# Keys left unnormalised in the gated DeltaNet prepass, their norm divided out beside them, with weight splits, loads and identity matmuls placed anew

**Trace summary.** One profiled execution on the slowest core, in us unless ns is written; L12 is line 12 of the kernel. 1 busy time (PEld: TensorE's weight loads), 2 busy tenths in 40 slices (PEclk: granted clock), 3 DMA queues, 4 the chain that ended last, 5 costly groups with the idle time before them and its releaser, 6 DMA issues.

```text
span 752.3 us, 11068 instructions; the slowest of 8 cores (744.4 to 752.3 us)
## 1 busy us (share of the span) xinstructions
PE 705.8 (94%) x3982; PEld 595.9 (79%) x3982; DVE 486.8 (65%) x764; ACT 306.0 (41%) x730; POOL 133.2 (18%) x126
## 2 busy tenths in 40 slices
PE   8999899999999999999899999889799799999894
PEld 6888778788888888888788888778687687787783
DVE  5956476866866776629789888585254445455465
ACT  1024535844834866412321321344244444554440
POOL 0111111520520432230000002200100000322042
PEclk9999999999999999999999999899799999999998
DMA  8916431571471464886343344976469888693301
GB/s 223 303 41 158 147 98 42 146 174 46 135 172 58 121 153 79 236 232 185 129 113 112 98 131 123 241 227 201 62 113 275 204 197 216 158 236 91 140 1 56
DMA packets 92651, 110.48 MB, mean 147 GB/s; under 512 B 32404, under 2 KB 64404, under 8 KB 91412
## 3 DMA queue, kind: packets, MB, share of 16 engines
q1 hardware_dynamic: 92084, 106.09, 53.2%
q10 hardware_dynamic: 512, 3.67, 1.6%
HBM read 73.43 MB, written 36.31 MB: 146 GB/s over the span
## 4 chain that ended last, share of the span: by engine, by line
PE 57%; DMA 13%; DVE 13%; issue 5%; ACT 4%; SPq 3%; POOL 3%; POOLq 0%; DVEq 0%; ACTq 0%
PE bank L901 31%; PE bank L888 5%; PE bank L941 4%; DVE inv_tmp L1596 3%; DVE inv_X L1600 3%; DMA dram_k_hi<-ring 2%; DMA chain_vb<-dram_g_vb 2%; POOL w_lo L1063 2%; DMA dram_k_lo<-ring 2%; PE bank L926 2%; PE bank L968 2%; DMA dram_g_XT<-inv_N 2%; PE bank L803 2%; PE bank L851 2%; DMA x_raw<-in_xT 2%
## 5 line engine op out<-in xcount | busy, mean ns | idle before, releaser
L901 PE MATMUL bank<-x_hi,w_hi 128*128 128x512 f32 (+2 forms) x608 | 231.7, 381 | 7.3 <-DVE w_lo L1607 3.6
L901 PE MATMUL bank<-x_hi,w_lo 128*128 128x512 f32 (+2 forms) x608 | 225.5, 371 | 0.0
L901 PE MATMUL bank<-x_lo,w_hi 128*128 128x512 f32 (+2 forms) x608 | 225.1, 370 | 0.0
L901 PEld LDWEIGHTS bank<-x_hi,w_hi 128*128 128x128 f32 x608 | 116.2, 191 | 26.4 <-DVE w_lo L1607 4.1
L901 PEld LDWEIGHTS bank<-x_hi,w_lo 128*128 128x128 f32 x608 | 116.0, 191 | 19.8
L901 PEld LDWEIGHTS bank<-x_lo,w_hi 128*128 128x128 f32 x608 | 116.2, 191 | 17.6
L1536 DVE SCALAR_TENSOR_TENSOR conv_acc<-conv_u,constants,conv_acc 128x512 f32<-128x512 f32 (+1 forms) x108 | 88.1, 816 | 33.6 <-ACT conv_acc L1233 30.9
L1398 ACT ACTIVATE att_p<-bank,constants 128x256 f32<-128x256 f32 (+1 forms) x128 | 59.1, 467 | 57.7 <-PE bank L927 48.1
L941 PE MATMUL bank<-att_p,att_v 128*128 128x256 f32 (+1 forms) x256 | 77.1, 384 | 0.0
L1625 DVE TENSOR_REDUCE constants<-bank 128x1 f32<-128x512 f32 x48 | 32.8, 689 | 42.1 <-PE bank L851 41.6
L1596 DVE TENSOR_TENSOR inv_tmp<-inv_N,inv_X 128x63 f32<-128x63 f32 (+31 forms) x63 | 55.5, 882 | 2.9 <-DVE ring L1507 0.2
(11 more groups left out here) (184 smaller groups left out, 1096.1 us busy)
## 6 DMA issues: line engine op xcount, KB each, us to landing
w_raw<-in_w SPq DMA_DIRECT2D x31, 512.0 KB, 4.2
x_raw<-in_xT SPq DMA_DIRECT2D x14, 512.0 KB, 10.2
dram_k_hi<-ring SPq DMA_DIRECT2D x16, 256.0 KB, 6.1
dram_k_lo<-ring SPq DMA_DIRECT2D x16, 256.0 KB, 6.2
dram_g_vb<-conv_vb SPq DMA_DIRECT2D x16, 256.0 KB, 3.1
conv_grow<-dram_gates SPq DMA_DIRECT2D x16, 256.0 KB, 4.6
dram_g_kend<-conv_kend SPq DMA_DIRECT2D x16, 256.0 KB, 3.9
dram_g_kT<-conv_kT SPq DMA_DIRECT2D x16, 256.0 KB, 3.2
```

What stands on the lines that cost most here:

```text
L901: mm = pe.matmul(banks[bank_of(s)][:, 0:width_of(s)], w[t % 2][:, k * P:(k + 1) * P], x_cut(x, s, k), start=(k == 0 and n == 0), stop=(k = ...
```

**Old kernel.**

| what | value |
|---|---|
| time, median of 3 | 752.28 us (751.55 to 765.92) |
| profiled execution: its own time, and the span of its slowest core | 754.12 us, 752.3 us |
| spans of the 8 cores; granted clock, mean | 744.4 to 752.3 us; 0.978 to 0.987 |
| busy in the span | PE 705.8 (94%), VectorE 486.8 (65%), ScalarE 306.0 (41%), GpSimd 133.2 (18%) |
| PE busy in 100 to 150 us, 200 to 250 us, 400 to 450 us | 48.63, 49.71, 50.00 |
| PE busy in 465 to 475 us, 475 to 490 us, 530 to 540 us | 7.99, 13.25, 4.83 |
| granted clock in 475 to 490, 530 to 540, 590 to 600 us | 0.78, 0.81, 0.83 |
| matmuls of L793 (normalised key transposed back) | 64, at 272 ns each while pipelined with their neighbours |
| identity matmuls of L863 | 126 records, 17.4 us busy |
| chain of waits, 513.6 us on | ScalarE inv_N 513.61 for 1.11; DMA dram_g_XT<-inv_N 514.74 for 13.11; DMA chain_Xe<-dram_g_X 529.17 for 7.17; PE L950 at 536.38 |

**Task.**

```python
proj = einsum('bsd,dc->bsc', x, w_in)                 # 2048 x 1024 by 1024 x ~4112
qkv_a = silu(causal_short_conv(qkv_a, conv_w))        # 4 taps
# gated DeltaNet: 4 heads of 128, chunks (64 in the reference, 128 in the kernel)
q = q * rsqrt(sum(q * q) + 1e-6) * 128 ** -0.5
k = k * rsqrt(sum(k * k) + 1e-6)
k_beta = k * beta
lmat = where(strict, einsum('bhncd,bhnsd->bhncs', k_beta, k) * decay, 0.0)
sol = triangular_solve(lmat, concat([v * beta, k_beta * exp(gc)]))
value, k_cumdecay = sol[..., :dv], sol[..., dv:]
k_end = k * exp(g_last - gc)
def step(state, ...):                                  # one chunk after the other
    v_new = val_c - k_cumdecay @ state
    o_c = q_g @ state + attn_intra @ v_new
    state = state * exp(gl_c) + k_end.T @ v_new
# forgetting attention: 8 heads of 64, softmax(q.k/8 + cum_t - cum_s), causal
y = concat([norm(o_a) * silu(z_a), o_b * silu(z_b)])
out = layer_norm(2 ** 0.25 * x + y @ w_out)
```

**Change tried.** Keys stay as the convolution and SiLU leave them. Their Gram matrix is taken straight from them, and 1/(sum of squares) is multiplied into beta on the side of the source; v is scaled by the norm. So the normalised key, its transpose back and its copy out of PSUM are gone, the Gram matmuls come a slot earlier and alternate between two banks, and the key is stored straight from the result buffer of the convolution, of which there are six in place of three. All heads run k, v, q. After a narrow tile the high part of the next weights comes ahead of the evacuation on ScalarE, and the low part ahead of the convolution on VectorE. The first key and query loads come one slot earlier; the three loads of unit 44 go to units 60, 70 and 78, and the output weights of units 50, 54, 58, 62 to 50, 66, 84, 92. The shares of the inverse steps in the fv slots change. The identity matmuls stay in units 3 to 13 only.

```diff
-ORDER = (... for kind in (("v", "k", "q") if h < GH - 1 else ("k", "v", "q"))]
+ORDER = (... for kind in ("k", "v", "q")]
...
+def after_narrow(t):
+    return ORDER[t - 1][0] in NARROW
+RES = 6
-INV_FREE = {"fk": 4.0, "fv": 4.7}
+INV_FREE = {"fk": (4.0, 4.0, 4.0, 4.0), "fv": (5.4, 5.2, 4.2, 4.0)}
-OWN_LOAD, OWN_MASK, OUT_LOAD = 44, 84, 50
+OWN_LOAD_AT, OWN_MASK, OUT_LOAD_AT = (60, 70, 78), 86, (50, 66, 84, 92)
-INV_RELOAD, WARM_FROM = 21, 3
+INV_RELOAD, WARM_FROM, WARM_TO = 21, 3, 14
...  (SyncE)
-                if s == GATE_T_SLOT + 4:
+                if s == GATE_T_SLOT + 3:
...
+                    if s == sk + 3:
+                        sp.wait_ge(res_ready, CONV_N[sk] + 1)
+                        sp.dma_start(chunk_block("kT", h, b), chunks(res[CONV_N[sk] % RES])).then_inc(stored["kT"][m % 2], 16)
-                        store_block("kT", kT[m % 2], m, kT_ready, 2)
-                if s == LAST_FULL[0] + 3:
+                if s == LAST_FULL[0] + 2:
                     load_keys(0)
                     load_queries(0)
-                if s == LAST_FULL[2] + 3:
+                if s == LAST_FULL[2] + 2:
                     load_values(0)
...
-                if un == OWN_LOAD:
+                for at, (dst, own) in zip(OWN_LOAD_AT, ((late["dt"], ...), (late["q"], ...), (za, ...))):
+                    if un == at:
...  (TensorE)
-                        done(pe, kn_ready, m - 2)
+                        done(pe, kend_ready, m - 2)
-                    if place == 2 and s == sk + 4:
-                        pe.wait_ge(kn_ready, m + 1)
-                        done(pe, kT_ready, m - 1)
-                        for i in range(PER):
-                            mm = pe.transpose(four(B_TN)[:, i, :], kn[:, i, :], ident)
-                        mm.then_inc(tn_done, 1)
-                    if place == 0 and s == sk + 6:
-                        pe.wait_ge(kT_ready, m + 1)
+                    if place == 0 and s == sk + 5:
+                        done(pe, LT_ready, m - 2)
+                        kT = chunks(res[CONV_N[sk] % RES])
                         for i in range(PER):
-                            mm = pe.matmul(four(B_G)[:, i, :], kT[m % 2][:, i, :], kT[m % 2][:, i, :], start=True, stop=True)
+                            mm = pe.matmul(four(B_G[m % 2])[:, i, :], kT[:, i, :], kT[:, i, :], start=True, stop=True)
-                if WARM_FROM <= un < CHAIN_FIRST - 4:
+                if WARM_FROM <= un < WARM_TO:
                     keep_warm_by_ident(3)
...  (GpSimd)
-                        pool.tensor_tensor(rk, kk, half[:, 0:PER], ALU.pow).then_inc(rk_ready, 1)
+                        pool.tensor_tensor(root_kk[:, PER * b:PER * (b + 1)], kk, half[:, PER:], ALU.pow).then_inc(root_ready, 1)
-                        pool.tensor_tensor(DT_beta(m), DT[m % DTS], wide(gcol[:, PER * b:PER * (b + 1), h], P), ALU.mult)
+                        pool.tensor_tensor(DT_beta(m), DT[m % DTS], wide(beta_kk[:, PER * b:PER * (b + 1)], P), ALU.mult)
...  (ScalarE)
+                for t in range(3, N_TILES):
+                    if SPLIT_AT[t] == s and after_narrow(t):
+                        high_part(t)
                 if s - 1 < N_SLOTS:
                     evac(s - 1)
-                        act.activation(flat(kT[m % 2]), banks[B_TN][:], ACT.Copy).then_inc(kT_ready, 1)
...  (VectorE)
-                        dve.tensor_scalar(vb[m % 2], four(B_VG), 0.5, None, ALU.mult).then_inc(vb_ready, 1)
+                        dve.wait_ge(root_ready, m + 1)
+                        dve.scalar_tensor_tensor(vb[m % 2], four(B_VG), 0.5, wide(roots, P), ALU.mult, ALU.mult).then_inc(vb_ready, 1)
...
-                        dve.wait_ge(rk_ready, m + 1)
-                        dve.tensor_tensor(kn, four(B_KC[m % 2]), wide(rk, P), ALU.mult).then_inc(kn_ready, 1)
-                        dve.tensor_tensor(kend[m % 2], kn, wide(kdec[:, cut, h], P), ALU.mult).then_inc(kend_ready, 1)
+                        dve.reciprocal(rkk, kk).then_inc(kk_steps, 1)
+                        dve.tensor_tensor(beta_kk[:, cut], rkk, gcol[:, cut, h], ALU.mult).then_inc(kk_steps, 1)
+                        dve.tensor_tensor(kdec_k, beta_kk[:, cut], kdec[:, cut, h], ALU.mult).then_inc(kk_steps, 1)
+                        dve.tensor_tensor(kend[m % 2], four(B_KC[m % 2]), wide(kdec_k, P), ALU.mult).then_inc(kend_ready, 1)
-                before_conv(s)
                 for item in EARLY_AT.get(s - 1, ())[0:2]:
                     maxima_of(item)
+                for t in range(3, N_TILES):
+                    if SPLIT_AT[t] == s and split_by_dve(t) and after_narrow(t):
+                        split(t)
+                before_conv(s)
```

More of the change, by code:

```diff
@@ L49 @@
 TAP_OF = {"q": 0, "k": GH, "v": 2 * GH}
-ORDER = ([("gate", 0), ("fk", 0), ("fk", 1)] + [(kind, h) for h in range(GH) for kind in (("v", "k", "q") if h < GH - 1 else ("k", "v", "q"))]
+ORDER = ([("gate", 0), ("fk", 0), ("fk", 1)] + [(kind, h) for h in range(GH) for kind in ("k", "v", "q")]
          + [("fk", 2), ("fk", 3), ("fq", 0), ("fq", 1), ("fv", 0), ("fq", 2), ("fq", 3),
@@ L135, in inverse_room @@
 def inverse_room(s):
-    return INV_FREE.get(SLOTS[s][1], 0) if s < N_SLOTS else 0 if s < END else INV_UNIT
+    return INV_FREE.get(SLOTS[s][1], (0,) * NB)[SLOTS[s][3]] if s < N_SLOTS else 0 if s < END else INV_UNIT
 def inverse_places():
@@ L307, in build @@
     U = 2 * QPAD + BLOCK
-    pre = carve("conv_", ARENA, end, [(f"u{i}", U) for i in range(3)] + [(f"res{i}", BLOCK) for i in range(3)]
-                + [(n, BLOCK) for n in ("sq", "kn", "vb0", "vb1", "kend0", "kend1", "kT0", "kT1", "DT0", "DT1", "DT2", "DT3",
+    pre = carve("conv_", ARENA, end, [(f"u{i}", U) for i in range(3)] + [(f"res{i}", BLOCK) for i in range(RES)]
+                + [(n, BLOCK) for n in ("sq", "vb0", "vb1", "kend0", "kend1", "DT0", "DT1", "DT2", "DT3",
                                         "grow0", "grow1", "acc", "DTown")])
     u = [pre[f"u{i}"] for i in range(3)]
-    res = [pre[f"res{i}"] for i in range(3)]
+    res = [pre[f"res{i}"] for i in range(RES)]
     acc = pre["acc"]
@@ L316, in chunks @@
         return ap.rearrange("p (i t) -> p i t", t=P)
-    sq, kn, DTown = chunks(pre["sq"]), chunks(pre["kn"]), chunks(pre["DTown"])
-    vb, kend, kT, grow = ([chunks(pre[f"{n}{i}"]) for i in range(2)] for n in ("vb", "kend", "kT", "grow"))
+    sq, DTown = chunks(pre["sq"]), chunks(pre["DTown"])
+    vb, kend, grow = ([chunks(pre[f"{n}{i}"]) for i in range(2)] for n in ("vb", "kend", "grow"))
     DT = [chunks(pre[f"DT{i}"]) for i in range(DTS)]
@@ L341, in build @@
     kdec, bexp, elast, qe, gexp = (con[n].rearrange("p (c h) -> p c h", h=GH) for n in ("kdec", "bexp", "elast", "qe", "gexp"))
+    root_kk, beta_kk = con["root_kk"], con["beta_kk"]
     fcol = con["fcol"].rearrange("p (h c) -> p h c", c=NCH)
     maxima = con["maxima"].rearrange("p (a k) -> p a k", k=NB)
-    mcol, kk, rk = con["mcol"], con["kk"], con["rk"]
+    mcol, kk, rkk, kdec_k = (con[n] for n in ("mcol", "kk", "rkk", "kdec_k"))
     gate_bias, gate_sign, gate_mult = (con[n][0:GATES] for n in ("gate_bias", "gate_sign", "gate_mult"))
@@ L724, in _ @@
                     load_inverse(1)
-                if un == OWN_LOAD:
-                    sp.dma_start(za, z_dram[0:GH].rearrange("k p t -> p k t")).then_inc(own_landed, 16)
-                    sp.dma_start(late["q"], gq_dram.rearrange("p h t -> p (h t)")).then_inc(own_landed, 16)
-                    sp.dma_start(late["dt"], dt_dram.rearrange("p h t -> p (h t)")).then_inc(own_landed, 16)
+                for at, (dst, own) in zip(OWN_LOAD_AT, ((late["dt"], dt_dram.rearrange("p h t -> p (h t)")),
+                                                        (late["q"], gq_dram.rearrange("p h t -> p (h t)")),
+                                                        (za, z_dram[0:GH].rearrange("k p t -> p k t")))):
+                    if un == at:
+                        sp.dma_start(dst, own).then_inc(own_landed, 16)
                 for item, n in CHAIN_AT.get(un - 1, ()):
@@ L774, in prepass @@
                         for i in range(PER):
-                            mm = pe.transpose(four(B_VG)[:, i, :], res[CONV_N[sv] % 3][:, i * P:(i + 1) * P], ident)
+                            mm = pe.transpose(four(B_VG)[:, i, :], res[CONV_N[sv] % RES][:, i * P:(i + 1) * P], ident)
                         mm.then_inc(tv_done, 1)
@@ L1055, in _ @@
             pool.wait_ge(gate_consts_set, 2)
-            pool.memset(half, -0.5)
+            pool.memset(half[:, 0:PER], -0.5)
+            pool.memset(half[:, PER:], 0.5)
             pool.memset(ones, 1.0).then_inc(pads_set, 1)
@@ L1118, in _ @@
                     pool.wait_ge(rows_set, 3)
-                if s == LAST_FULL[2] + 2:
+                if s == LAST_FULL[2] + 1:
                     pool.wait_ge(projected, LAST_FULL[2] + 1)
@@ L1294, in _ @@
                 for t in range(3, N_TILES):
-                    if SPLIT_AT[t] == s:
```

(29 more changed lines are left out.)

59 lines of the change are left out of this document (23 added, 36 removed).

**Estimate beforehand.** TensorE was taken to set the time. From 752.3 us the terms took off 7.0, 2, 2 and 3 and added 1.5 for the clock, giving about 740 us, between 731 and 750.

**Effect.** Faster: a run takes 1.5% less time than it did.

The changed kernel takes 741.14 us (median of 4 runs, 739.0 to 742.56); its ratio to the kernel before is 0.9854, with a 95% interval of 0.9812 to 0.9896. It is about 1.5% faster. A second set on another occasion gave 744.96 us (median of 6) and a ratio of 0.9834 (0.9782 to 0.9887). Ratios leave runs out in which one half of the chip was disturbed.

What follows compares the result with a forecast made beforehand.

Steps and rivals of the forecast that it cites:

- Transposes: Prepass: TensorE hardly stops, so 16 sets of four key transposes, 0.44 us each, come off the end: 7.0 us.
- Waits for weights and VectorE: TensorE's 3.6 us wait for VectorE's low weight parts: splitting first after narrow tiles, no key normalising, returns about 2 us.
- First loads one slot earlier: First maxima of the attention wait 2.6 us for queries; loads one slot earlier return about 2 us.
- Loads moved away from unit 44: Forget sums' 3.9 us wait stands where unit 44's three loads fill the queues; moving them counts 3 us.
- this repayment: Part of the 3 us from moving unit 44's loads is perhaps paid again by loads at units 60 to 92; unsized.
- Identity matmuls out of units 14 to 23: Their 5.8 us count nothing: TensorE waits longer for the inverse from DRAM; the lower clock behind it loses 1.5 us.
- The strongest rival: Half clock from 22 us before the inverse's reload, some 20 us more, ends near 760 us; slower by over 2%: 0.03.

**Why the prediction held in its total, and where its terms missed.**

The prediction was 740 us, between 731 and 750, with a chance of 0.61 for a change within 2%. Measured were 741.14 us and a ratio of 0.9854. The total was right partly by luck, because terms missed on both sides.

The main cause of the gain is time in the projection stage: its first 1,152 slot matmuls with the prepass went from 301.8 to 293.1 us (mean over the cores), 8.7 of the 13.3 us by which the mean core ended earlier. With the transposes alone put back this stage took 297.8 us, so 4.7 of the 8.7 are the transposes and 4.0 the rest of the change. The second is the earlier start of the first attention loads, 4.3 us.

**Transposes, predicted 7.0 us.** The step was that TensorE hardly stops there, so that the four transposes of each of 16 key blocks, 0.44 us a set by the spacing of starts, come off the end. The size was right: with them put back, the time of the small matmuls between the projection's, by the spacing of starts, rose from 27.0 to 34.1 us. As an effect on the end it was too high: the same kernel's stage grew by 4.7 us only, because TensorE's waits there fell from about 6.4 to 4.3 us. Part of the transposes had been filling time in which VectorE was behind. Pricing by the spacing of starts and not by the length of one was right: one of these instructions lasts 272 ns in the trace, and 64 times that would be 17.4 us. The Trainium skill, "TensorE: Matmul & The Clock Gate", Part 4 on PE-mode transpose, has about 275 ns for one of 128x128 in bf16 in a kernel's context. The trace agrees on that length for the float32 ones here (272 ns, median), and their starts are 0.11 us apart.

**Waits for weights and VectorE, predicted 2 us.** In sum with the transposes the prediction had 9.0 us, and the two stages up to the last narrow tiles gave 8.7 and 0.8. But the named wait, 3.6 us for low parts of weights made by VectorE, only went to 2.9 on the slowest core (4.4 to 3.7 and 3.0 on average over the cores). This step named the wrong wait. What fell were waits in the prepass, from 6.9 to 4.3 us on average with the transposes put back: 1.5 us for low parts of weights made by GpSimd, 1.1 us for VectorE's normalised key, which is no longer made, and 1.7 of 2.0 us for its scaled v, less a new 1.1 us that ends in no release the profile shows. Which part of the change ended which of these was not tested one by one. Without the transposes 2 us of new waits came in their place.

**First loads one slot earlier, predicted 2 us.** Measured 4.3 us from before to changed, and 5.3 us when the loads alone were put one slot later again. The mechanism was right and the size too small. The term counted only the wait of 2.6 us, and 1.7 us more came off the stage. Behind the wait TensorE ran at half its clock: the same 256-column matmuls started 0.21 us apart at a granted clock of 0.50 and 0.12 apart once the wait was gone. The Trainium skill, the same page, Part 1, section "What's actually happening", puts the two states at 1.2 GHz after idling and 2.4 GHz after sustained work; the windows at 0.50 and 1.00 agree with it.

**Loads moved away from unit 44, predicted 3 us.** This step missed. Units 44 to 60 did get 4.6 us shorter, but hardly by the moved loads: with these and the output weights back at their old units the stage took 30.8 us, 0.4 more than with them moved, against 35.0 before the change. Where the other 4.2 us come from no run tells. The loads do cause part of the wait for the forget sums (3.4 us before, none in the changed kernel, 1.9 with the three loads back), but what they leave there they take elsewhere: units 72 to 90 got 3.6 us longer, and the recurrence's waits for its blocks in them rose from 0.9 us to 3.4 and 2.8; with the three loads back they were 1.9 us, with the output weights back too 0.5. With the three loads back at unit 44 the kernel took 0.9828 of before, the changed one beside it 0.9834. With the output weights back too it took 0.9821, and the mean core ended 3 us earlier than in the changed kernel. The prediction named this repayment ("part of it perhaps paid again") and gave it no size; it was the whole. Whether the output weights at units 66 and 84 cost the remaining 1.7 us of units 72 to 90 (32.8 against 31.1) stays open, since that is a difference of single executions, and units 44 to 60 scatter from 29.2 to 30.9 us over kernels that differ only elsewhere.

**Identity matmuls out of units 14 to 23, predicted 0 with 1.5 us lost to the clock.** The zero was right: with them back, the kernel took 0.9824 of before and units 0 to 24 took 37.9 us against 37.2 and 38.1. The path was not. The step was that TensorE reaches the wait for the inverse earlier and waits longer there. But that wait, 5.2 us on the core that was read, was 2.4 us on average over the cores before and 2.5 after. The time was lost earlier: units 12 to 20 were 3.4 us shorter without the identity matmuls, and at unit 20 a wait for the third head's keys (3.5 us on average over the cores, 0.3 with the matmuls) took as much. The clock did cost something, at that wait and not behind the inverse: between units 20 and 24 seven of eight cores had 3.4 or 6.8 us at half clock (5.5 on average over all), and none had any with the matmuls. Without waits and identity matmuls these four units took 10.2 - 3.7 = 6.5 us in the changed kernel and 7.4 - 0.5 - 2.6 = 4.3 us with the matmuls, so about 2 us went to the clock; this is an estimate from one execution of each. It was paid out of what the matmuls had cost, and came on top of nothing. Units 24 to 44 went from 34.2 to 35.3 us, yet with the identity matmuls kept they took 35.8, so those 1.1 us don't come from leaving them out.

The strongest rival, half clock from unit 14 on and 760 us, didn't come as stated: between units 12 and 20 of the changed kernel no core recorded any half clock, without the identity matmuls. It came from the wait at unit 20 on, for 5.5 us on average and not for some 20.

**What to carry to other kernels.**

Price a group of pipelined TensorE instructions by the spacing of starts with and without it, and then ask how much of it stood where another engine was behind: in an almost full stream, 7.0 us of transposes put back cost 4.7. A wait can cost more than its length: ahead of the attention 2.6 us of waiting cost 4.3 us of the stage, and 3.7 us cost 5.3, each with a stretch at half clock behind it. Moving transfers away from a wait only helps if the place they go to has room; look at the waits of the stage that receives them before counting the gain. Read a wait on all cores before building on it: the slowest core had 5.2 us where the mean was 2.4, and in the changed kernel's first profile it was the one core of eight whose clock stayed up at unit 20.

**What the runs showed of the hardware that was not expected.**

The wait for the inverse depends on when a core gets there. In one execution of the changed kernel the four cores that came to unit 24 at 515.9 to 519.9 us waited 4.1 to 4.8 us for the inverse, and the four that came at 523.0 to 525.1 us waited 0.3 to 1.0. Units 24 to 44 took 37.0 to 39.9 us on the early cores and 31.0 to 31.7 on three of the late ones (35.4 on the fourth, which waited 1.8 us more at unit 36). So 3 to 4.5 us more of waiting went with 5 to 9 us more of the stage, half clock behind the wait included, and all but one core came to unit 44 between 554.7 and 557.0 us. An early core had nothing left of its lead.

TensorE's rate in the dense stretches of the kernel before and of the first execution of the changed one was the same on all cores with all 8 at work: 512-column matmuls on fp32r operands started 0.227 us apart in the projection, at a granted clock of 1.00. In the six other profiled executions this was not always so. Some of cores 4 to 7 (in pairs 4 and 5, 6 and 7, or all four) had stretches of 4 to 16 us at a granted clock of 0.81, neither of the two usual levels, and 512-column matmuls started 0.262 us apart in them. Two such starts and a window of core 4 in the second execution of the changed kernel:

```profile
405.41 0.43 PE L902 MATMUL bank<-x_hi,w_hi 128*128 128x512 f32 x1
405.68 0.43 PE L902 MATMUL bank<-x_lo,w_hi 128*128 128x512 f32 x1
```

```profile
405.00:410.00 5.00, 5.00 (x35) 4.79 (x34) 4.22 (x5) 3.19 (x5) 0.00 (x0) 0.82 0.04 14
```

Cores 0 to 3 had none of it in any execution. The readings above don't rest on it: on cores 0 to 3 alone the first 1,152 projection matmuls took 301.8 us before, 293.8 and 292.5 changed and 298.0 with the transposes back, the last narrow tiles 22.9, 18.9 and 19.1, and 23.7 with the first loads later, and units 72 to 90 31.1 us before, 35.3 and 35.7 changed and 30.5 with own loads and output weights back. The comparison with the own loads alone at unit 44 is less safe, as both executions had such stretches.
